# Three rearrangements in a hybrid decoder step on 8 cores: whole-block roots, a decode one step earlier, weights requested at other places

## The edit

GpSimd requests the q weights and `wbg` at the start as before, and the k and v weights only when VectorE has normalized twelve tiles. In q k v the `rn` buffers go: Ln writes a slab's logarithm into the block's own `sq` buffer, one Exp works on all 2080 columns there, and one product per block follows. In delta, GpSimd does the first `gtri` before anything else; the fills' weights are requested behind it, the clearing of S is in step -1, and the loads of `wlr`, `wv0` and the fill of `lrbT` stand behind step -1's P0. Decode b is in step b (0 to 15). The samples' output begins in step 16, and the last transposes come behind it. The weights of the next stage are requested in step 15, once TensorE has read `kvT` for the last time, and kept through the barrier.

```diff
         def pool_w_qkv():
-            for g in range(3):
+            pool.dma_start(out=wsl[0][:, :, :], in_=w_in_blk(0, 512)).then_inc(ld_wq[0], 16)
+            pool.dma_start(out=wbg[:, :, :], in_=w_in_blk(BA, 8)).then_inc(ld_bg, 16)
+            pool.wait_ge(d_hb, 12)
+            for g in (1, 2):
                 pool.dma_start(out=wsl[g][:, :, :], in_=w_in_blk(g * 512, 512)).then_inc(ld_wq[g], 16)
-            pool.dma_start(out=wbg[:, :, :], in_=w_in_blk(BA, 8)).then_inc(ld_bg, 16)
...
+        def act_rn(cc):
+            root = sq[cc % 2]
+            for s, (c0, n) in enumerate(SLABS):
+                r = 5 * cc + s
+                act.wait_ge(p_ss, r + 1)
+                af(root[:, c0:c0 + n], PB[4 + r % 2][:, 0:n], AF.Ln, bias=eps_col[:, 0:1]).then_inc(a_lns, 1)
+            act.wait_ge(a_lns, 5 * cc + 5)
+            if cc < 4:
+                af(root[:, :], root[:, :], AF.Exp, scale=-0.5, bias=eps_col[:, 1:2]).then_inc(a_rn, 1)
             else:
+                af(root[:, :], root[:, :], AF.Exp, scale=-0.5).then_inc(a_rn, 1)
...
         def dve_qk(cc):
+            dve.wait_ge(a_rn, cc + 1)
+            tt(qkv(cc, slice(0, NT)), sv[cc % 2][:, :], sq[cc % 2][:, :], ALU.mult).then_inc(d_qk, 1)
+            tt(decq[:, cc, :], sv[cc % 2][:, DEC0:NT], sq[cc % 2][:, DEC0:NT], ALU.mult).then_inc(d_qk, 1)
...
             for step in range(-2, 17):
-                Q, F, b = step + 1, step + 2, step - 1
+                Q, F, b = step + 1, step + 2, step
                 if F < 17:
                     gtri_of(F)
+                if step == -2:
+                    pool.dma_start(out=wfl[:, :, :], in_=w_in_blk(QB, 512)).then_inc(ld_fl, 16)
+                if step == -1:
+                    pool.memset(S[:, :, :].rearrange("p h c -> p (h c)"), 0.0)
+                    pool.memset(Sbf[:, :, :].rearrange("p h c -> p (h c)"), 0.0).then_inc(g_zero, 1)
...
+                if step == 15:
+                    pool.wait_ge(p_kk, 17)
+                    pool.wait_ge(p_kq, 17)
+                    pool.wait_ge(p_kv, 17)
+                    pool.dma_start(out=wv1[:, :, :], in_=w_in_blk(VB + 512, 512)).then_inc(ld_v1, 16)
+                    pool.dma_start(out=wza[:, :, :], in_=w_in_blk(ZA, 512)).then_inc(ld_za, 16)
+                    pool.dma_start(out=wrb[:, :, :], in_=w_in_blk(RB, 1024)).then_inc(ld_rb, 16)
...
+                if step == -1:
+                    pool.dma_start(out=wlr[:, :, :], in_=w_in_blk(LRB, 16)).then_inc(ld_lr, 16)
+                    pool.dma_start(out=wv0[:, :, :], in_=w_in_blk(VB, 512)).then_inc(ld_v0, 16)
+                    pool.memset(lrbT[:, :], 1.0).then_inc(g_lr, 1)
...
                 if rec:
                     pe_kvo(R, 0)
+                if R == 16:
+                    pe.wait_ge(d_df, 3)
+                    pe.wait_ge(d_dt, 16)
+                    mm(PB[0][:, 0:64], ones_f[:, :], fin[:, 0:64]).then_inc(p_df, 1)
...
-            pe_oT(16)
-            pe.wait_ge(d_df, 3)
-            pe.wait_ge(d_dt, 16)
-            mm(PB[0][:, 0:64], ones_f[:, :], fin[:, 0:64]).then_inc(p_df, 1)
             pe.wait_ge(d_df, 6)
             mm(PB[0][:, 64:128], ones_f[:, :], fin[:, 0:64]).then_inc(p_df, 1)
+            pe_oT(16)
...
         def pool_gla():
-            pool.dma_start(out=wv[1][:, :, :], in_=w_in_blk(VB + 512, 512)).then_inc(ld_v1, 16)
-            pool.dma_start(out=wza[:, :, :], in_=w_in_blk(ZA, 512)).then_inc(ld_za, 16)
-            pool.dma_start(out=wrb[:, :, :], in_=w_in_blk(RB, 1024)).then_inc(ld_rb, 16)
             pool.memset(Sb[:, :, :].rearrange("p h c -> p (h c)"), 0.0)
```

More of the change, by code:

```diff
@@ L223, in build @@
         cvs = [sb("cv%d" % i, [128, NT], F32) for i in range(2)]
-        rn = [sb("rn%d" % i, [128, 416], F32) for i in range(2)]
         sdc_sb = sb("sdc_sb", [52, 1536], F32)
@@ L540, in act_qkv @@
                 act_sq(2 * p + 1)
-                act_rn(p)
+                act_rn(2 * p)
+                act_rn(2 * p + 1)
                 if p == 0:
@@ L697, in build @@
         ld_lr, ld_v0, g_lr, ld_gk = sem("ld_lr"), sem("ld_v0"), sem("g_lr"), sem("ld_gk")
+        m_steps = sb.top
+        sb.top = m_top
+        wv1, wza = sb("wv1", [128, 8, 512], BF16), sb("wza", [128, 8, 512], BF16)
+        wrb = sb("wrb", [128, 8, 1024], BF16)
+        m_wb = sb.top
+        sb.top = m_steps
+        ld_v1, ld_za, ld_rb = (nc.alloc_semaphore(name=x) for x in "ld_v1 ld_za ld_rb".split())
         def nsq(t):
@@ L732, in pool_delta @@
         def pool_delta():
[L733 to L738, removed]
             hb = dbc[:, 0:64].rearrange("p (h b) -> p h b", h=4)
@@ L1005, in pe_delta @@
             for step in range(-2, 17):
-                R, Q, F, b = step, step + 1, step + 2, step - 1
-                rec, inv, first, dec = R >= 0, 0 <= Q < 17, F < 17, b >= 0
+                R, Q, F, b = step, step + 1, step + 2, step
+                rec, inv, first, dec = R >= 0, 0 <= Q < 17, F < 17, 0 <= b < 16
                 two = rec and len(chunks(R)) == 2
@@ L1285, in dve_dec_dt, with dve_dec_products, dve_dec_output @@
             tt(dtmp[:, :, :], heads(0), bc(decq[:, 4:8, b], 128), ALU.mult).then_inc(d_dt, 1)
+        hb4 = lambda t: t.rearrange("p (h b) -> p h b", h=4)
+        def dve_dec_products():
+            tt(hb4(fin[:, 0:64]), decq[:, 0:4, :], decq[:, 4:8, :], ALU.mult).then_inc(d_df, 1)
+            tt(hb4(odec[:, :]), ksq[:, :, :, 0].rearrange("p b h -> p h b"), hb4(dbc[:, 0:64]), ALU.mult)
+        def dve_dec_output():
+            dve.wait_ge(p_df, 1)
+            tt(hb4(fin[:, 64:128]), derr[:, :, :].rearrange("p b h -> p h b"), hb4(PB[0][:, 0:64]), ALU.mult).then_inc(d_df, 1)
+            dve.wait_ge(d_df, 4)
+            tt(odec[:, :], odec[:, :], fin[:, 64:128], ALU.add).then_inc(d_df, 1)
+            dve.wait_ge(d_df, 5)
+            tt(fin[:, 0:64], odec[:, :], odec[:, :], ALU.mult).then_inc(d_df, 1)
         def dve_delta():
-            dve.wait_ge(g_zero, 1)
             for step in range(-2, 17):
-                R, Q, F, b = step, step + 1, step + 2, step - 1
-                rec, inv, first, dec = R >= 0, 0 <= Q < 17, F < 17, b >= 0
+                R, Q, F, b = step, step + 1, step + 2, step
+                rec, inv, first, dec = R >= 0, 0 <= Q < 17, F < 17, 0 <= b < 16
                 two = rec and len(chunks(R)) == 2
+                if step == -1:
+                    dve.wait_ge(g_zero, 1)
                 if rec:
                     dve_vn(R, 0)
+                if R == 16:
+                    dve_dec_products()
                 if inv:
@@ L1308, in dve_delta @@
                     dve_vn(R, 1)
+                if R == 16:
+                    dve_dec_output()
                 if inv:
```

58 lines of the change are left out of this document (11 added, 47 removed).

## The program it belongs to

```python
h = rmsnorm(x, norm_mix)
q, k, v, ... = split(h @ w_in)
q, k, v = silu(causal_dwconv(q, k, v))        # width 4
q = l2norm(q) * DK ** -0.5 ; k = l2norm(k)    # a * rsqrt(sum(a*a) + eps) over 128 channels
o_a, S_a = gated_delta(q, k, v, g, beta)      # prompt: chunks of 64; samples: one step from a state
o_b, S_b = gla(qb, kb, vb, lg)                # the same with per-channel decay
x = x + (sig(ga) * (o_a' @ w_a) + sig(gb) * (o_b' @ w_b)) @ w_o
x = x + (gelu(dwconv(h2 @ w_up)) * (h2 @ w_gate)) @ w_down ; y = rmsnorm(x)
```

## Baseline

| what | value |
|---|---|
| runs shown (median of 3) | 1851.02 us (1848.99 to 1894.02) |
| profiled execution | 1862.76 us |
| its slowest core's span (core 5) | 1861.2 us |
| spans of the eight cores | 1827.1 to 1861.2 us |
| PE, DVE, ACT, POOL busy on core 5 | 86%, 56%, 44%, 18% |
| chain that ended last | PE 51% of the span |

### One profiled run, no edit

How to read it: one execution, slowest core, us unless ns; L and a number is a source line. 1 busy time by engine, 2 the same in 40 slices (tenths; PEclk the granted TensorE clock), 3 DMA queues, 4 the chain that set the end, 5 groups by cost and what they waited for, 6 DMA issues and landing times.

```text
span 1861.2 us, 29326 instructions; the slowest of 8 cores (1827.1 to 1861.2 us)
## 1 busy us (share of the span) xinstructions
PE 1593.1 (86%) x9360; PEld 897.7 (48%) x9360; DVE 1043.8 (56%) x1705; ACT 818.2 (44%) x1849; POOL 337.5 (18%) x294
## 2 busy tenths in 40 slices
PE   1776747887888868888989899999989999999998
PEld 0433324555555534555555555555555455554553
DVE  1677663666666634555565532333347766565668
ACT  2477643554555525666665442333343131131136
POOL 0010013343344320122112211222110000100000
PEclk9899866886888858888887699999999999999999
DMA  8400012002000024112311681221193431333314
GB/s 182 108 1 1 0 29 34 23 24 47 24 24 24 24 54 77 46 46 66 71 46 46 128 152 38 74 74 56 38 243 109 53 40 18 46 40 40 40 22 182
DMA packets 94547, 111.40 MB, mean 60 GB/s; under 512 B 6386, under 2 KB 77810, under 8 KB 94330
## 3 DMA queue, kind: packets, MB, share of 16 engines
q0 software_dynamic: 44768, 37.28, 14.3%
q1 hardware_dynamic: 47528, 71.27, 12.6%
q10 hardware_dynamic: 2104, 0.98, 0.3%
HBM read 115.75 MB, written 31.04 MB: 79 GB/s over the span
## 4 chain that ended last, share of the span: by engine, by line
PE 51%; DVE 4%; ACT 3%; issue 2%; DMA 2%; DVEq 0%; POOL 0%; ACTq 0%; POOLq 0%; SPq 0%
PE pb L117 50%; DVE onb L134 1%; ACT fE L123 1%; PE pb L120 1%; DMA wsl<-w_ffn_in 1%; DMA wv<-w_in 1%; DVE gtmp L126 1%; ACT L123 1%; DVE gat L126 0%; DVE cvf L134 0%; DVE Sb L134 0%; ACT jk L123 0%; DVE obT L126 0%; ACT eE L123 0%; DVE kt L126 0%
## 5 line engine op out<-in xcount | busy, mean ns | idle before, releaser
L117 PE MATMUL pb<-hT,wsl 128*128 128x416 bf16 x2240 | 410.9, 346 | 20.5 <-ACT pre L123 17.5
L117 PEld LDWEIGHTS pb<-hT,wsl 128*128 128x128 bf16 x2240 | 222.1, 100 | 207.7 <-issue 41.7
L123 ACT ACTIVATE preF<-pb 128x416 f32<-128x416 f32 x110 | 56.4, 522 | 276.8 <-PE pb L117 276.8
L117 PE MATMUL pb<-wsl,aT 128*128 128x512 bf16 (+1 forms) x748 | 163.1, 379 | 0.6 <-DVE aT L126 0.6
L126 DVE TENSOR_TENSOR x<-x,pb 128x512 f32<-128x512 f32 (+1 forms) x136 | 93.3, 686 | 55.5 <-PE pb L117 54.1
L117 PEld LDWEIGHTS pb<-wsl,aT 128*128 128x128 bf16 (+1 forms) x748 | 72.3, 98 | 90.5 <-issue 5.1
L126 DVE TENSOR_TENSOR aT<-gu,pb 128x416 bf16<-128x416 bf16 x110 | 61.9, 585 | 89.4 <-PE pb L117 58.2
L134 DVE SCALAR_TENSOR_TENSOR cvf<-preF,pw,cvf 128x2064 f32<-128x2064 f32 x44 | 104.2, 2368 | 4.6
L1491 POOL TENSOR_TENSOR Sgn<-Sgn,gtmp 128x1024 f32<-128x1024 f32 x16 | 37.9, 2366 | 293.9 <-DVE gtmp L126 293.9
L134 DVE SCALAR_TENSOR_TENSOR cv<-pre,pq,cv 128x2064 f32<-128x2064 f32 x36 | 85.3, 2368 | 3.8
L117 PE MATMUL pb<-wv,hT 128*128 128x512 bf16 (+1 forms) x288 | 80.8, 431 | 7.0 <-DMA wv<-w_in 7.0
(11 more groups left out here) (295 smaller groups left out, 3082.4 us busy)
## 6 DMA issues: line engine op xcount, KB each, us to landing
wsl<-w_ffn_in POOLq DMA_DIRECT2D x22, 512.0 KB, 8.3
x1d<-xr SPq DMA_DIRECT2D x20, 416.0 KB
xst<-xp SPq DMA_DIRECT2D x16, 512.0 KB, 14.6
Sg<-sg SPq DMA_DIRECT2D x16, 512.0 KB, 5.8
ng_s<-Sgn SPq DMA_DIRECT2D x16, 512.0 KB, 3.9
x<-x1d SPq DMA_DIRECT2D x16, 512.0 KB, 14.7
y_p<-preF SPq DMA_DIRECT2D x15, 512.0 KB, 2.6
xr<-xp SPq DMA_DIRECT2D x18, 416.0 KB
```

Of the source, the lines that this page charges most:

```text
L117: return pe.matmul(out, lhsT=lhsT, rhs=rhs, start=first, stop=last)
L123: return act.activation(out=out, in_=in_, func=func, **kw)
```

## On the chip

The kernel now needs 2.3% less time.

The kernel after the change takes 1804.86 us (median of 4 runs), the one before 1850.5 beside it. The ratio is 0.9772, with a 95% interval of 0.9754 to 0.979: 2.3% faster, some 42 us by the ratio. Five more rounds gave 0.9767 (0.9723 to 0.981). The prediction was 1814.5. The range (1799 to 1832) held the time; the forecast's own range (1808 to 1820) did not, and the rival that the clock helps everywhere (1805) lies within 0.2 us of it.

What follows compares the result with a forecast made beforehand. TensorE work left alone fills half the span; waits at four places could give time. Core 5: 12 + 9 + 0.6 - 0.5 + 7.4 + 9 = 37.5 us, less 1, off the 1851.0 median: 1814.5 us, range 1799 to 1832.

Steps and rivals of the forecast that it cites:

- the clock helps everywhere: Rival, whole kernel: fewer TensorE gaps; 14 us from roots, 10.5 next stage, 14 first stage, so 1805; chance 20%.
- First normalization: First stage: later k and v weights let x tiles land sooner; 12 us gained on core 5 (7 to 14).
- Roots: q k v stage: whole-block roots take four stretches to 16 us each; 9 us gained (0 to 14).
- The first rival: q k v stage: sums run at 1.2 GHz and whole-block roots give nothing, so 1823.5 us; chance 20%.
- Delta's start: Start of delta: first fill weights issued sooner behind gtri; 0.6 us gained, not 5 (0.5 to 2.9).
- Decode and delta's end: Delta: decode moved one step earlier costs 0.5 us (0 to 2); shorter end gains 7.4 (5.5 to 8.3).
- Next stage: Stage after delta: 6.95 us weight wait goes, 2 from clock; 9 us on core 5 (6 to 10.5).
- The slow x loads: Rival, first normalization: tile 6 lands at 37, gaining 7 us or less instead of 12; so 1825; chance 12%.
- the broken overlap: Rival, q k v: sum, Ln and hand-over never overlap, stretches 35 us; slower, 1891; turns slower past 24.7; chance 3%.

Runs made afterwards that it cites:

- the sums twice: Changed kernel with every sum over the 128 channels done twice into the same bank; ratio 0.9851 (0.983 to 0.9872), q k v 187.7 us.

## Afterwards

### Why the prediction was right or wrong

**First normalization: right on cores like core 5, too much on the others.** Core 5 gained 12.0 us (83.7 to 71.7) as forecast, tile 6 arrived near 34, and no engine waited for the moved weights. Cores like core 1 gained 2.5 to 6.6 us, 3.7 on the mean, where 5.5 was forecast: on core 1 the waits for x shrank by 5.8 and the stage by 3.0 only. On the mean of all, with two profiles of each kernel, it is 8.3 against a forecast 8.75.

**Roots: right in the loop, wrong in the size taken.** The term was 9 us, from stretches of 16 between 14.7 and 18.3. They are 14.8 to 15.8 on core 5, where they were 17.7 to 19.0 (the prediction's 17.6 to 18.9 left out the end of the last product), and the stage is 11.7 shorter. The working gave both ends nearly: 14.7 against the shortest, 14.8, and 18.3 against the 18.4 with the sums twice. But I took the middle because both clock levels stood in the rows of before, and the upper one held for most of the time. Windows of the changed kernel on core 5 in the third and fourth stretch (us, busy of PE, PEld, DVE, ACT and POOL, granted clock, DMA share, GB/s):

```profile
166.00:180.00 14.00, 11.18 (x42) 5.18 (x43) 4.08 (x4) 10.62 (x17) 0.00 (x0) 1.00 0.00 1
199.00:213.00 14.00, 10.82 (x40) 4.98 (x41) 6.03 (x6) 10.82 (x15) 0.00 (x0) 1.00 0.00 1
```

The clock is 1.00 in both, with TensorE busy for 11 of the 14 us. Over the four stretches of core 5 it is 0.89 to 1.00, where it was 0.72 to 0.91. It is lower in the third and fourth stretch of core 6, 0.79 and 0.83, and these still take only 16.6 us. That the clock is higher because the sums are denser is argued and not shown. The first rival, the sums at 1.2 GHz, by which the roots give nothing, fell with these rows.

**Delta's start: right.** 0.6, not 5: the first fill starts 12.4 us behind the start of `dvb` on the mean of the cores, where it started 12.6, and what gtri gained is a longer wait for the load.

**Decode and delta's end: the tail was overestimated.** 7.4 was forecast for the end, between 5.5 and 8.3; the tail gives 5.3 on the mean, under the lower bound, and 2.9 on core 5. The mechanism was named: the stores beside the weights were the lower bound, 2.8 us under the upper. They cost 3.6, and without them the tail would give 8.8. Against that, delta up to there is 1.9 shorter, where the start and the added decode together came to 0.1. For the stage that is 7.2 against 7.5; but the two profiles of the changed kernel differ by 2.8 us in delta, so that this sum comes out is luck as far as the record shows.

**Next stage: the term that failed.** 9 us on cores like core 5 and 5.5 on the others; measured 12.7 on core 5, 9.2 on core 1 and 10.1 on the mean. The waits were read rightly. Half the wait on cores like core 1 was right too (3.32). What was mis-sized is the clock behind the gap, taken as 2 out of 0 to 3.5 from one fill of 3.57 us against one of 1.89. It is 4.7 on the mean, beyond that bound, and near 6 on cores 1 and 5, where more than one fill and the small sums between them ran at the lower level; on core 0, where one fill did, it is 1.8, near the 2 that was taken.

**The rivals.** "The clock helps everywhere" came nearest in time, 1805. Its size for the next stage, 10.5, was met (10.1), its 14 for the roots were 11.7 and its 14 for the first stage 12 on core 5; the rest of its sum came from GLA's main part, which it did not name, so that its time is met is in part luck. The slow x loads fell with tile 6 at 34.6 (37 wanted), the broken overlap with stretches of 14.8 (24.7 wanted).

**The sum.** On the mean of the cores the terms came to 32.5 us, and 43.6 were measured: 2.7 more from the roots, 2.9 from GLA's start, 5.0 from its main part, 1.3 behind it, the rest small. The forecast took its 36.5 from core 5. That core lay 22 us above the mean in its execution: 9 from its GLA main part (360.2 us against 351.2), 4 from the first normalization, 4 from delta, the rest small. In the second profile of before another core was the slowest, with 354.3 in that part. So core 5 told rightly what waits there are, but not how the slowest of eight would move. That the time fell into the wide range is owed in part to GLA's main part, which no term had.

### What to carry to other kernels

Price a gap on TensorE by what runs behind it as well: list the next few matmuls at the duration that they have in a full stretch, take the difference of the first one as the lower bound and that of all of them as the upper, and look on several cores which of the two is met. A load requested earlier can meet the stores for which a barrier waits; move ahead only as much as is used at once. And where eight cores run the same program, read each stage on all of them before taking a number from the slowest.

### What had not been expected of the hardware

A 3.3 us gap on TensorE cost 9.2 us, and one of 7.45 us on another core cost 9.2 as well: behind the gap the clock cost some 5 us or some 1.5, and the length of the gap does not tell which. The same main part of GLA takes 338 to 360 us on different cores, with the granted clock (0.93 to 0.84) beside it and no longer waits of TensorE.
